# Latent attention's operands: query tiles first, turns two products behind

**Trace summary.** One profiled execution on the slowest core, in us unless ns is written; L12 is line 12 of the kernel. 1 busy time (PEld: TensorE's weight loads), 2 busy tenths in 40 slices (PEclk: granted clock), 3 DMA queues, 4 the chain that ended last, 5 costly groups with the idle time before them and its releaser, 6 DMA issues. The chain is left out here.

```text
span 3550.3 us, 44758 instructions
## 1 busy us (share of the span) xinstructions
PE 3388.7 (95%) x17888; PEld 2708.0 (76%) x17888; DVE 1752.6 (49%) x3023; ACT 1257.1 (35%) x2189; POOL 212.6 (6%) x268
## 2 busy tenths in 40 slices
PE   8988999999999999999999998999999978989999
PEld 6466887888766878888878757888888737868887
DVE  6544544333425854533346683544444437854443
ACT  3223433232335853433222232311123437742232
POOL 1041101000100001000000010000001010000000
PEclk9999999999999999999999999999999989999999
DMA  4276311232311023122311101111123300012222
GB/s 174 96 291 249 119 72 72 95 119 95 113 48 48 2 75 128 48 95 95 118 72 64 57 24 72 48 48 71 59 83 103 115 22 1 2 72 95 95 95 83
DMA packets 31880, 304.53 MB, mean 86 GB/s; under 512 B 4064, under 2 KB 8160, under 8 KB 11488
## 3 DMA queue, kind: packets, MB, share of 16 engines
q1 hardware_dynamic: 31712, 302.20, 23.4%
HBM read 300.09 MB, written 2.10 MB: 85 GB/s over the span
## 5 line engine op out<-in xcount | busy, mean ns | idle before, releaser
L717 PE MATMUL psum<-operand_rounded,weights_rest 128*128 128x512 f32 (+1 forms) x1328 | 501.8, 378 | 0.2
L718 PE MATMUL psum<-operand_rounded,weights_rounded 128*128 128x512 f32 (+1 forms) x1328 | 498.8, 376 | 0.0
L719 PE MATMUL psum<-operand_rest,weights_rounded 128*128 128x512 f32 (+1 forms) x1328 | 498.6, 375 | 0.0
L651 DVE TENSOR_TENSOR weights_rest<-ring,weights_rounded 128x1024 fp32r<-128x1024 f32 x160 | 199.7, 1248 | 401.5 <-ACT operand_rounded L612 401.5
L321 PE MATMUL psum<-operand_rounded,weights_rest 128*128 128x512 f32 (+1 forms) x1056 | 376.4, 356 | 5.5 <-DVE weights_rest L394 4.4
L322 PE MATMUL psum<-operand_rounded,weights_rounded 128*128 128x512 f32 (+1 forms) x1056 | 376.0, 356 | 0.0
L611 ACT ACTIVATE weights_rounded<-ring 128x1024 fp32r<-128x1024 f32 x160 | 169.2, 1058 | 436.1 <-PE psum L719 412.5
L717 PEld LDWEIGHTS psum<-operand_rounded,weights_rest 128*128 128x128 f32 x1328 | 250.9, 189 | 48.0 <-DVE weights_rest L642 2.6
L718 PEld LDWEIGHTS psum<-operand_rounded,weights_rounded 128*128 128x128 f32 x1328 | 250.8, 189 | 45.5 <-issue 0.5
L719 PEld LDWEIGHTS psum<-operand_rest,weights_rounded 128*128 128x128 f32 x1328 | 250.5, 189 | 45.3
L323 PE MATMUL psum<-h_rest,weights_rounded 128*128 128x512 f32 (+1 forms) x704 | 236.4, 336 | 0.0
(11 more groups left out here) (515 smaller groups left out, 6432.6 us busy)
## 6 DMA issues: line engine op xcount, KB each, us to landing
ring<-in_ff_w SPq DMA_DIRECT2D x32, 2048.0 KB, 7.9
ring<-in_w_mod SPq DMA_DIRECT2D x24, 2048.0 KB, 8.1
ring<-in_ffn_up SPq DMA_DIRECT2D x22, 2048.0 KB, 7.9
ring<-in_ffn_down SPq DMA_DIRECT2D x33, 1024.0 KB, 4.8
ring<-in_xa_wk SPq DMA_DIRECT2D x4, 2048.0 KB, 8.0
ring<-in_xa_wv SPq DMA_DIRECT2D x4, 2048.0 KB, 8.8
ring<-in_xa_wq SPq DMA_DIRECT2D x4, 2048.0 KB, 7.8
ring<-in_xa_wo SPq DMA_DIRECT2D x4, 2048.0 KB, 7.9
```

What stands on the lines that cost most here:

```text
L651: dve.tensor_tensor(part("weights", "rest", s, r, D), weight_rows(s, r), part("weights", "rounded", s, r, D).bitcast(F32), ALU.subtract).t ...
L717: nc.tensor.matmul(out, rest, top_in, start=first and not behind, stop=False)
L718: nc.tensor.matmul(out, top, top_in, start=False, stop=False)
L719: mm = nc.tensor.matmul(out, top, rest_in, start=False, stop=last and (not behind or m % 2 == 1))
```

**Starting point.**

| | us |
|---|---|
| time, median of 3 runs (lowest, highest) | 3554.47 (3552.51, 3556.24) |
| profiled execution, own time | 3552.11 |
| its span | 3550.3 |
| TensorE busy over the span | 3388.7 (95%) |
| first and last start of a turn (L4261) | 2851.4, 2947.3 |
| granted clock of TensorE over the span, mean | 0.984 |

**Task.**

```python
def _mla_queries(a_q, q_a_norm, w_uq, q_norm, rope):
    B, L, _ = a_q.shape
    q = (_rms_norm(a_q, q_a_norm) @ w_uq).reshape(B, L, MLA_HEADS, QK_HEAD_DIM)
    q = _rms_norm(q, q_norm)
    q = jnp.concatenate([q[..., :QK_NOPE_DIM], _rope_2d(q[..., QK_NOPE_DIM:], rope)], axis=-1)
    return q

def _mla_keys_values(a_kv, kv_a_norm, w_ukv, k_norm, rope):
    B, L, _ = a_kv.shape
    ckv = _rms_norm(a_kv[..., :KV_LORA_RANK], kv_a_norm)
    k_pe = a_kv[..., KV_LORA_RANK:]
    kv = (ckv @ w_ukv).reshape(B, L, MLA_HEADS, QK_NOPE_DIM + V_HEAD_DIM)
    k_nope, v = kv[..., :QK_NOPE_DIM], kv[..., QK_NOPE_DIM:]
    k_pe = jnp.broadcast_to(k_pe[:, :, None, :], (B, L, MLA_HEADS, QK_ROPE_DIM))
    k = _rms_norm(jnp.concatenate([k_nope, k_pe], axis=-1), k_norm)
    if rope is not None:
        k = jnp.concatenate([k[..., :QK_NOPE_DIM], _rope_2d(k[..., QK_NOPE_DIM:], rope)], axis=-1)
    return k, v
```

**Change tried.** The ten items of `mla_operands` are taken in another order: the four query tiles first, then the six key tiles. On TensorE the hand-written order becomes a loop: product i, then the first half of the turn of item i - 2, then (for queries) the last third of product i or (for keys) the values of the tile before, then the second half of that turn. ScalarE, VectorE and GpSimd go through the items in the same order. The keys' latents and rotary features move out of the region of Q to the free end of a weight slot; the weights of keys and values are loaded at the start of `mla_operands` into the context columns of x; the load of the query weights no longer waits for the end of `latent_product`.

```diff
@@ -3991,15 +3991,17 @@
     nc = k.nc
     k.change_arena(26624 + 6 * TOK + 16)
     K, Q, V = k.region(0, MLA_HEADS, TOK), k.region(12288, MLA_HEADS, SEQ), k.region(20480, TOK // P, D)
-    akv, kpe = k.region(12288, TOK), k.region(13056, TOK)
+    tail = k.plan[k.loaded + 1]["first"] % 2 * SLOT + 3072
+    akv, kpe = k.ring[:, tail:tail + TOK], k.region(13056, TOK)
+    key_pe = k.ring[:, tail + TOK:tail + TOK + TOK // P * MLA_ROPE].rearrange("p (b d) -> p b d", d=MLA_ROPE)
     aq_squared, akv_squared = k.region(13824, 2, SEQ), k.region(14848, TOK)
-    wukv, aq, rope = k.region(15616, 2048), k.region(26624, 2, SEQ), k.region(29440, 2, TT, MLA_ROPE)
+    aq, rope = k.region(26624, 2, SEQ), k.region(29440, 2, TT, MLA_ROPE)
     norm.begun = 1
     norm.placed_later(0)
-    k.load_later([(wukv, k.dram["mla_w_ukv"][0]), (rope, k.dram["rope"])], "mla_tables")
+    k.load_later([(rope, k.dram["rope"])], "mla_tables")
 
     latent_product(k, norm, groups, aq, akv, kpe, aq_squared, akv_squared)
-    mla_operands(k, K, Q, V, aq, akv, kpe, aq_squared, akv_squared, wukv, rope)
+    mla_operands(k, K, Q, V, aq, akv, kpe, aq_squared, akv_squared, key_pe, rope)
...
@@ -4058,7 +4060,6 @@
             k.load_head(sp, w, 2)
             k.start_loads(sp)
             k.loaded += 1
-            sp.wait_ge(*made.at(len(work)))
             k.prefetch(sp)
...
@@ -4126,7 +4127,8 @@
     lat = k.region(30208, 8, latents)
     pe_sum, k_gain = k.region(30288, 8), k.region(30296, 1)
     crossed = k.region(30304, H, MLA_ROPE)
-    raw, raw_squared, gained, key_pe, key_crossed = (k.region(17664 + 192 * i, KB, MLA_ROPE) for i in range(5))
+    raw, raw_squared, gained, key_crossed = (k.region(17664 + 192 * i, KB, MLA_ROPE) for i in range(4))
+    wukv = k.x[:, :, SEQ:TOK]
...
 
     def is_key(i):
-        return i < KB
+        return i >= TT
 
     def width(i):
         return 64 if is_key(i) else MLA_QK
 
     def tokens_at(i):
 
-        if is_key(i):
-            return 2 * (0, 1, 0, 2, 1, 2)[i]
-        return 3 * ((i - KB) % 2)
-
-    def values_at(b):
-        return 2 * (2, 1, 0, 0, 1, 2)[b]
+        return 2 * (i % 2) if is_key(i) else 3 * (i % 2)
...
     def copied_by_act(i, q):
-        return not is_key(i) or q != 1
+        return not is_key(i) or q != 3
...
-            def keys(b):
-
-                if b >= 2:
-                    pe.wait_ge(*(scaled.at(1), v_copied.at(1), v_copied.at(2), scaled.at(4))[b - 2])
-                if b == 0:
-                    pe.wait_ge(*tables_landed.at(32))
+            def latent_halves(b, first):
+                at = 4 if first else 2 * (b % 2)
                 for half in range(2):
-                    mm = nc.tensor.matmul(k.bank(tokens_at(b) + half), akv[:, b * P:(b + 1) * P], wukv[:, half * BANK:(half + 1) * BANK],
-                                          start=True, stop=True)
-                mm.then_inc(made.sem, 1)
+                    mm = nc.tensor.matmul(k.bank(at + half).rearrange("p (a n) -> p a n", a=2), akv[:, b * P:(b + 1) * P],
+                                          wukv[:, first + 2 * half:first + 2 * half + 2, :], start=True, stop=True)
+                return mm
 
             def values(b):
 
-                if b:
-                    pe.wait_ge(*(scaled.at(2), scaled.at(3), v_copied.at(3), scaled.at(5), scaled.at(6))[b - 1])
-                for half in range(2):
-                    mm = nc.tensor.matmul(k.bank(values_at(b) + half), akv[:, b * P:(b + 1) * P],
-                                          wukv[:, 1024 + half * BANK:1024 + (half + 1) * BANK], start=True, stop=True)
-                mm.then_inc(v_made.sem, 1)
-
-            def queries(b):
-
-                if b < 2:
-                    pe.wait_ge(*v_copied.at(KB - 1 + b))
-                else:
-                    pe.wait_ge(*scaled.at(KB + b - 1))
-                if b == 0:
-                    pe.wait_ge(*wuq_landed.at(16))
-                at = tokens_at(KB + b)
-                for third in range(3):
+                pe.wait_ge(*(v_copied.at(b) if b else scaled.at(TT)))
+                latent_halves(b, 4).then_inc(v_made.sem, 1)
+
+            def queries(b, thirds):
+
+                at = tokens_at(b)
+                for third in thirds:
                     for t in range(2):
                         mm = nc.tensor.matmul(k.bank(at + third), aq[:, t, b * P:(b + 1) * P], wuq[:, t, third * BANK:(third + 1) * BANK],
                                               start=(t == 0), stop=(t == 1))
-                mm.then_inc(made.sem, 1)
-
-            def turn(i):
-
-                pe.wait_ge(*scaled.at(i + 1))
-                pe.wait_ge(*pe_filled.at(i + 1))
-                for q in range(4):
+                if 2 in thirds:
+                    mm.then_inc(made.sem, 1)
+
+            def turn(i, half):
+
+                if half == 0:
+                    pe.wait_ge(*scaled.at(i + 1))
+                    pe.wait_ge(*pe_filled.at(i + 1))
+                for q in (2 * half, 2 * half + 1):
                     n = 4 * i + q
                     if n >= 2:
                         if copied_by_act((n - 2) // 4, (n - 2) % 4):
@@ -4262,33 +4248,26 @@
                                                  k.c("ident"))
                     mm.then_inc(turned.sem, 1)
...
-            latent_sums()
-            keys(0)
-            keys(1)
-            values(0)
-            keys(2)
-            turn(0)
-            values(1)
-            keys(3)
-            turn(1)
-            values(2)
-            keys(4)
-            turn(2)
-            keys(5)
-            turn(3)
-            values(3)
-            turn(4)
-            values(4)
-            values(5)
-            queries(0)
-            queries(1)
-            turn(5)
-            queries(2)
-            turn(6)
-            queries(3)
-            turn(7)
-            turn(8)
-            turn(9)
+            pe.wait_ge(*wuq_landed.at(16))
+            for i in range(ITEMS + 2):
+                if 2 <= i < ITEMS:
+                    pe.wait_ge(*scaled.at(i - 1))
+                if i < TT:
+                    queries(i, (0, 1))
+                elif i < ITEMS:
+                    if i == TT:
+                        pe.wait_ge(*tables_landed.at(32))
+                    latent_halves(i - TT, 0).then_inc(made.sem, 1)
+                if i >= 2:
+                    turn(i - 2, 0)
+                if i < TT:
+                    queries(i, (2,))
+                if 0 <= i - TT - 1 < KB:
+                    values(i - TT - 1)
+                if i == 0:
+                    latent_sums()
+                if i >= 2:
+                    turn(i - 2, 1)
...
+            def copy_heads(i, quarters):
+                for q in quarters:
                     if copied_by_act(i, q):
                         act.wait_ge(*turned.at(4 * i + q + 1))
                         dst, src = head_copy(i, q)
...
+            square(0)
...
-            square(0)
-            for i in range(ITEMS + 1):
-                if i + 1 < ITEMS and i + 1 != KB:
-                    square(i + 1)
+            for i in range(ITEMS + 2):
+                if 0 < i < ITEMS:
+                    square(i)
+                if i >= 2:
+                    copy_heads(i - 2, (0, 1))
                 if i < ITEMS:
                     guess_of(i)
-                if i == 0:
-
-                    act.wait_ge(*lat_step.at(4))
-                if 1 <= i <= 3:
-                    copy_values(i - 1)
-                if i >= 1:
-                    copy_heads(i - 1)
-                if 4 <= i <= 5:
-                    copy_values(i - 1)
-                if i == 5:
-                    copy_values(5)
-                    square(KB)
+                if 0 <= i - TT - 1 < KB:
+                    copy_values(i - TT - 1)
+                if i >= 2:
+                    copy_heads(i - 2, (2, 3))
...
+            total(0)
...
-            total(0)
-            for i in range(ITEMS):
-                if i + 1 < ITEMS and i + 1 != KB:
-                    total(i + 1)
-                if 1 <= i <= KB:
-                    copy_heads(i - 1)
-                scale_of(i)
-                if i + 1 == KB:
-                    total(KB)
+            for i in range(ITEMS + 2):
+                if 0 < i < ITEMS:
+                    total(i)
+                if i < ITEMS:
+                    mean_of(i)
+                    scale_of(i)
+                if i >= 2:
+                    copy_heads(i - 2)
...
+            step(nc.gpsimd.tensor_tensor(cos_q, rope[:, 0], gains("q_pe", TT), ALU.mult))
+            step(nc.gpsimd.tensor_tensor(sin_q, rope[:, 1], gains("q_pe_partner", TT), ALU.mult))
             pool.wait_ge(*raw_copied.at(1))
             step(nc.gpsimd.tensor_tensor(gained, raw, gains("k_pe", KB), ALU.mult))
...
-            for i in range(KB):
-                pool.wait_ge(*item_dve.at(3 * i + 2))
+            turn = Chain(pool, rotary_step)
+            for b in range(TT):
```

(30 more changed lines are left out.)

**After the run.** The kernel now needs 1.0% less time.

The changed kernel took 3518.9 us (median of 4 runs, 3515.5 to 3520.1) against 3554.1 us for the kernel before (4 runs, one more than in the table of before): a ratio of 0.990, with a 95% interval of 0.9885 to 0.9914. That is 35.2 us less. The profiled execution took 3520.05 us, its span is 3518.3 us.

What follows compares the result with a forecast made beforehand. The prediction took TensorE's work and waits in the operand stage as the bound: 70 us of work at full clock plus 15 us of remaining waits, 85 us against 112.6, so 27 us less: 3527 us, range 3516 to 3541.

Steps and rivals of the forecast that it cites:

- That the stage is all that moves, and that it is waits that go: Stage making latent attention's operands, 112.6 us: only it changes; its gain reaches the end; TensorE idles 32 us there.
- TensorE's own work is 70 us, at the full clock: Operand stage: product records 45 us, half turns 21, small sums about 4; 70 us if TensorE never waits.
- The waits that stay, 15 us: TensorE, operand stage: 5 us where query products meet query turns, 5 in six key iterations, 5 for the drain.
- the drain: End of the operand stage: TensorE's remaining wait for the last two tiles, estimated at 5 us.
- Why the waits go: Operand stage: turning tiles two products after making them gives scaling and the rotary part two products' time; 27 us less.
- The prediction's other reason: Operand stage: query products, the largest block of work, come first, where nothing has to be waited for; no separate size.
- That the early load costs nothing: Operand stage: the early query-weight load and later key-weight load cost nothing that TensorE sees.
- The feared side: Operand stage: ScalarE and VectorE's fixed order holds TensorE beyond two products, clock stays lower; stage 120 us, 3562 us; slower 0.02.

**Why the prediction was right about the direction and short on the size.**

The forecast was 3527 us (27 less), range 3516 to 3541; measured were 3518.9 us (35.2 less, of which the stage gave 33.6 in the profiled executions).

**That the stage is all that moves, and that it is waits that go:** right. The stage went from 113.1 to 79.5 us, and the rest of the span from 3437.2 to 3438.8 us.

**TensorE's own work is 70 us, at the full clock:** right in size, but by luck, as two errors cancel. Busy time is 70.1 us, but at a mean clock of 0.94. The pieces that it was summed from, 1.88 us for a product of four records and 1.04 us for half a turn, end with a tail in which the next piece has already begun: back to back they follow each other after 1.72 and 0.87 us. By these spacings, and 3.8 us of small sums, the work is some 62.5 us at the full clock (an estimate), and the lower clock filled it up.

**The waits that stay, 15 us:** the terms that were sized too high; 9.4 us were measured. The two iterations in which a query product meets a query turn wait 2.02 us each, not 2.6; the six iterations with a key product 1.5 us together, not 5; the drain, the turns of the last two tiles, 3.8 us up to the attention, not 5.

**Why the waits go:** this step failed. The prediction said that the change turns a tile two products after it was made, and that this gives the scaling on VectorE and the rotary part on GpSimd their time. The kernel before did that already: its timeline has the third key product at 2848.88 us and only then, at 2852.24, the turn of the first tile. What held it was the order of the other two engines: ScalarE squared tile i + 1 ahead of the inverse-root steps of tile i, and VectorE summed tile i + 1 ahead of scaling tile i, while the product of tile i + 1 waited for the scaling of tile i - 1. So product, square, sums and scaling ran one after the other, 13.1 us from one query product to the next, of which the product itself takes 7.2 us, partly at the lower clock (5.2 us at the full one). The prediction's other reason, that the query products come first, where nothing has to be waited for, is borne out; it is the smallest of the three parts below.

The largest single cause of the 35 us is this ring: taking it apart is worth 12.6 us of the stage in the kernel before, and putting it back costs 20.1 us in the new one. The rest is the order of the pieces on TensorE and queries first. The runs give three parts of the stage's 33.6 us:

- With nothing but those two pairs of steps swapped in the kernel before, the stage took 100.5 us, 12.6 less, and the kernel 3536.2 us. Put back in the new kernel (with turns undivided and the values copied first), the old order cost 20.1 us, 99.5 us of stage instead of 79.4. That it is worth more there may be because less else holds the tiles back; no run shows that.
- With the whole new loop but keys first and all operands in their old places, the stage took 89.3 us: 11.2 less again. Here the values product stands ahead of the second half of a turn, where with the swap alone TensorE waited 1.8 us for ScalarE's copies; a key tile takes 5.2 us instead of 7.4. The division of turns into halves adds nothing over the stage: with queries first, turns undivided and the values ahead of them, it took 79.4 us, against 79.5 with halves.
- Queries first, with the moved operands and the early load that this needs, give the last 9.8 us. Two of the four query products then meet no turn, none waits for the last values to be copied out of its PSUM banks (2.1 us with keys first), and the rotary part of the queries never stands at the end, where with keys first it held TensorE 2.9 us.

The parts are differences between kernels that change more than one thing each, so the second and third are sums over a few causes; what the moved operands cost by themselves was not measured.

**That the early load costs nothing:** right, but the prediction passed over that it is needed. With the load of the query weights back behind the end of the stage before, the first query product waited 6.7 us for it, and the kernel took 3524.5 us.

**The feared side:** that the fixed order of ScalarE and VectorE holds TensorE for longer than two products cover, 3562 us. It was the right thing to fear, of the wrong kernel: the kernel before had such an order, and with an order that closes two rings (square ahead of the inverse root, and ahead of the copy of the values) the new one, with turns undivided, took 3553.9 us.

Of the 33.6 us, 10.5 are not waits but busy time, nearly all from the clock: TensorE's busy time fell from 80.65 to 70.12 us for the same instructions, with the granted clock up from 0.83 to 0.94. The prediction had this gain, by taking all products at the full clock.

**What to carry to other kernels.**

When one engine's product waits for a buffer that another engine frees, write down for each engine which tile each step belongs to, and look for steps of an old tile that stand behind steps of a tile whose product still waits: such an order turns double buffers into single ones, and swapping two steps on each engine removes it. The sign in a timeline is a scaling or copy that starts right after the sums of the **next** tile, on a period that is the sum of all steps. Then give the consumer's wait something independent to run (here the values product), and put the tiles with the longest tail of side work first.

The Trainium skill, "Perfetto Trace Analysis", Optimization Strategy, says that the same gap coming again and again can mean too few buffers in SBUF or PSUM. No run here gave a tile more banks, and yet the order alone took 12.6 us off a stage of 113.1, 8.1 of them idle time of TensorE and the rest busy time at a higher clock: try the order before the memory.

**What the hardware showed that was not expected.**

The granted clock fell in a stretch in which TensorE had no idle time at all. In the changed kernel the first query product runs at the higher of the two levels (2.4 GHz), then come 28 records of products of a single column and six small transposes, 4.6 us of them, and the clock falls to the lower level (1.2 GHz) and stays there into the second query product:

```profile
core 0: us, PE busy (x) PEld busy (x) DVE busy (x) ACT busy (x) POOL busy (x), PEclk, DMA share, GB/s
2837.00:2842.00 5.00, 5.00 (x12) 2.24 (x13) 0.00 (x0) 0.00 (x0) 0.00 (x0) 1.00 0.78 239
2842.00:2844.00 2.00, 2.00 (x19) 1.89 (x17) 0.21 (x1) 1.45 (x1) 0.83 (x2) 1.00 1.09 460
2844.00:2846.00 2.00, 2.00 (x13) 1.98 (x13) 1.54 (x1) 0.00 (x0) 0.00 (x0) 0.59 0.98 418
...
2847.00:2848.00 1.00, 1.00 (x2) 0.48 (x2) 0.97 (x4) 0.00 (x1) 0.60 (x2) 0.50 0.00 0
...
2850.00:2851.00 1.00, 1.00 (x2) 0.34 (x1) 0.39 (x3) 0.44 (x3) 0.03 (x1) 0.50 0.00 0
```

TensorE is busy for the whole of each of these stretches. The twelve records of the first query product took 5.39 us, the next twenty 11.07 us: 0.45 and 0.55 us each. The same happens in the kernel before, behind the same small products (clock 0.50 from 2839 to 2842 us). The Trainium skill, "TensorE: Matmul & The Clock Gate", The HAM clock gate, says that the gate follows how busy TensorE has been recently. In these rows the clock fell with TensorE busy for 100% of every stretch since 2837 us, so the busy time of the profile does not foretell it. No run here leaves the small products out, so that they are the cause is not shown.
